# Two experts per pass, a new order of the first loads and of the last dense chunk, and buffers placed at multiples of 64 bytes, in a two-layer decoder trunk

### What does this kernel compute?

```python
def swiglu(h, w_gate, w_up, w_down):              # 1024 -> 3584 -> 1024
    return (jax.nn.silu(h @ w_gate) * (h @ w_up)) @ w_down

def moe_swiglu(h, w_router, w_gate, w_up, w_down):
    logits = (h @ w_router).astype(jnp.float32)
    top_v, top_i = lax.top_k(logits, TOP_K)       # 2 of 8
    top_p = jax.nn.softmax(top_v, axis=-1)
    combine = jnp.sum(jax.nn.one_hot(top_i, N_EXPERTS) * top_p[..., None], axis=-2)
    out = jnp.zeros_like(h)
    for e in range(N_EXPERTS):
        out = out + combine[..., e:e + 1] * swiglu(h, w_gate[e], w_up[e], w_down[e])
    return out

def reference(x, ...):
    for layer in range(DEPTH):                    # 2
        x = x + hybrid_mixer(rmsnorm(x, mix_norm_w[layer]), ...)
        h = rmsnorm(x, ffn_norm_w[layer])
        x = x + (swiglu(h, ...) if layer % 2 == 0 else moe_swiglu(h, ...))
    return rmsnorm(x, final_norm_w)
```

### What was edited?

Experts are taken in pairs. put_in is 256 columns wide and one gather fills ex_hi and ex_lo for both experts of a pair, in two halves of 16 matmuls. The joint from the even to the odd expert has no gather: the last down product of the even one comes after the odd one's first gate and up, and the even one's result is put back between the odd one's second gate units. ex_act takes both the silu and the product. At the start the order of the first loads is: first half of x, the identity alone, the norm weights, second half of x; the other constants come later. TensorE runs products of zeros while it waits, and turns the second half of x after the first product. In the last dense chunk the up product comes ahead of the down product of the chunk before, and the hidden values are turned between that chunk's two down units, into buffers of their own. The final norm weights are loaded at the end instead of ahead of the experts. Each buffer's place is rounded to 64 bytes. The core of the diff:

```diff
 
-        at = [(nc.sbuf_base + 31) // 32 * 32]
+        at = [(nc.sbuf_base + 63) // 64 * 64]
 
         def place(name, shape, dt):
             size = int(np.prod(shape[1:])) * (2 if dt == BF16 else 4)
             t = nc.alloc_sbuf_tensor_at(name, shape, dt, offset=at[0])
-            at[0] += (size + 31) // 32 * 32
+            at[0] += (size + 63) // 64 * 64
             return t
 
...
         at[0] = after_xT
         tok_hi = place("tok_hi", [P, 2, D], F32R)
         tok_lo = place("tok_lo", [P, 2, D], F32R)
         deep = place("deep", [P, RAW, UNIT], F32)
+        ex_act = place("ex_act", [P, 512], F32)
         assert at[0] <= nc.sbuf_usable_end, at[0]
         at[0] = region
-        ex_hi = place("ex_hi", [P, KT, P], F32R)
-        ex_lo = place("ex_lo", [P, KT, P], F32R)
-        ex_act = place("ex_act", [P, 512], F32)
...
+        ex_lo = place("ex_lo", [P, KT, 2 * P], F32R)
+        assert at[0] <= after_xT, at[0]
+        at[0] = norm_w_at
         exT_hi = place("exT_hi", [P, 4, P], F32R)
         exT_lo = place("exT_lo", [P, 4, P], F32R)
-        assert at[0] <= after_xT, at[0]
+        assert at[0] <= norm_w_at + D * 4, at[0]
...
-            for t in range(2):
-                sp.dma_start(res[:, t, :], x[0, t * P:(t + 1) * P, :]).then_inc(x_in[t], 16)
-            sp.dma_start(cst[:], consts).then_inc(consts_in, 16)
+            sp.dma_start(res[:, 0, :], x[0, 0:P, :]).then_inc(x_in[0], 16)
+            sp.dma_start(cst[:, 0:P], consts[:, 0:P]).then_inc(ident_in, 16)
+            sp.dma_start(norm_w[:], mix_norm_w[0:1, :].partition_broadcast(P)).then_inc(norm_w_in, 16)
+            sp.dma_start(res[:, 1, :], x[0, P:2 * P, :]).then_inc(x_in[1], 16)
 
             def load(j, src, r=0):
...
+                if q == 0:
+                    keep_warm(10)
                 turn_normed(q, 0)
                 if q:
                     pe.wait_ge(res_added, 2 * q)
                 else:
-                    turn_normed(q, 1)
+                    keep_warm(8)
                 wait_split(pe, j, 0)
                 pe.wait_ge(xT_lo_ready, 4 * q + 2)
                 half_products(0, 0)
-                if q:
-                    turn_normed(q, 1)
+                turn_normed(q, 1)
                 wait_split(pe, j + 1, 0)
                 half_products(1, 0)
...
                         deep_unit(DENSE0 + 6 + h, dnT_hi, dnT_lo, 2 * h, SUMS, False, False, i)
+                up_then_gate(DENSE0 + 32, 0, FCH - 2)
                 for h in range(2):
-                    wide_unit(DENSE0 + 38 + h, xT_hi, xT_lo, 4 * h, [2, 3])
+                    wide_unit(DENSE0 + 36 + h, xT_hi, xT_lo, 4 * h, [2, 3])
+                deep_unit(DENSE0 + 38, dnT_hi, dnT_lo, 0, SUMS, False, False)
                 turn(FCH)
+                deep_unit(DENSE0 + 39, dnT_hi, dnT_lo, 2, SUMS, False, False)
                 pe.wait_ge(dnT_hi_ready, FCH)
                 pe.wait_ge(dnT_lo_ready, FCH)
-                deep_pair(DENSE0 + 40, dnT_hi, dnT_lo, 0, SUMS)
+                deep_pair(DENSE0 + 40, last_hi, last_lo, 0, SUMS)
 
             def route():
...
+            def gather(half):
+
+                for k in range(4):
+                    o = ps[:, (6, 4)[half] + k // 2, (k % 2) * SEQ:(k % 2) * SEQ + SEQ]
+                    d = slice((4 * half + k) * P, (4 * half + k + 1) * P)
                     for t in range(2):
-                        mm(o, tok_hi[:, t, k * P:k * P + P], put_in[:, t, :], start=(t == 0), stop=False)
-                        last = mm(o, tok_lo[:, t, k * P:k * P + P], put_in[:, t, :], start=False, stop=(t == 1))
-                    if k % 4 == 3:
-                        last.then_inc(gathered_ps, 1)
+                        mm(o, tok_hi[:, t, d], put_in[:, t, :], start=(t == 0), stop=False)
+                        last = mm(o, tok_lo[:, t, d], put_in[:, t, :], start=False, stop=(t == 1))
+                last.then_inc(gathered_ps, 1)
 
             def experts(base, done):
 
-
-
-                gather(done + 1)
+                def ex_unit(j, odd, kt0, bank, r=0):
+
+                    wait_split(pe, j, r)
+                    s, slots = j % SPLIT, slice(odd * P, odd * P + P)
+                    for k in range(4):
+                        cols = slice(k * 512, k * 512 + 512)
+                        last = three(ps[:, bank, :], ex_hi[:, kt0 + k, slots], ex_lo[:, kt0 + k, slots],
+                                     w_hi[:, s, cols], w_lo[:, s, cols],
+                                     start=(kt0 == 0 and k == 0), stop=(kt0 == 4 and k == 3))
+                    last.then_inc(unit_used, 1)
+
+                def down(j, r, stop):
+                    for h in range(2):
+                        deep_unit(j + h, exT_hi, exT_lo, 2 * h, EX_SUMS, False, stop and h == 1, r)
+
+                pe.wait_ge(put_in_ready, done // 2 + 1)
+                for half in range(2):
+                    gather(half)
                 for h in range(2):
-                    pe.wait_ge(ex_lo_ready, 2 * done + h + 1)
-                    wide_unit(base + h, ex_hi, ex_lo, 4 * h, [0])
...
+                def pair_of(p, last_one):
+                    r = p * (2 * FCH)
...
+                        pe.wait_ge(ey_lo_ready, e + odd + 1)
+                        pe.wait_ge(put_back_ready, e + odd + 1)
+                        for t in range(2):
+                            for half in range(2):
+                                o, cols = ps[:, 4 + 2 * t + half, :], slice(half * 512, half * 512 + 512)
+                                mm(o, put_back[:, t * P:t * P + P], ey_hi[:, cols], start=True, stop=False)
+                                last = mm(o, put_back[:, t * P:t * P + P], ey_lo[:, cols], start=False, stop=True)
+                            last.then_inc(back_ps, 1)
+
...
+                        ex_unit(base + 2 + h, 0, 4 * h, 1, r)
+                    pe.wait_ge(res_added, e * 2 + 6)
+                    put_back_of(0)
+                    pe.wait_ge(routed, 1)
+                    open_sums([2, 3])
+                    with pe.Fori(0, FCH - 1) as i:
+                        step(base + 4, 0, f + i + 1, r + i)
+
+                    j = base + 4 + (FCH - 1) * RAW
+                    pe.wait_ge(ex_silu, f + FCH)
+                    for h in range(2):
+                        ex_unit(j + h, 1, 4 * h, 0, r)
+                    turn(f + FCH)
+                    for h in range(2):
+                        ex_unit(j + 2 + h, 1, 4 * h, 1, r)
+                    pe.wait_ge(exT_lo_ready, f + FCH)
+                    down(j + 4, r, True)
+
+                    j += RAW
+                    pe.wait_ge(ex_silu, f + (FCH + 1))
+                    ex_unit(j, 1, 0, 0, r)
+                    back_of(0)
+                    ex_unit(j + 1, 1, 4, 0, r)
+                    pe.wait_ge(res_added, e * 2 + 8)
+                    turn(f + (FCH + 1))
+                    put_back_of(1)
+                    open_sums([2, 3])
+                    for h in range(2):
+                        ex_unit(j + 2 + h, 1, 4 * h, 1, r)
+                    pe.wait_ge(exT_lo_ready, f + (FCH + 1))
+                    down(j + 4, r, False)
+
+                    with pe.Fori(0, FCH - 2) as i:
+                        step(j + RAW, 1, f + i + (FCH + 2), r + i)
+                    turn(f + 2 * FCH)
+                    if not last_one:
+                        pe.wait_ge(put_in_ready, p + (done // 2 + 2))
+                        gather(0)
+                    pe.wait_ge(exT_lo_ready, f + 2 * FCH)
+                    if not last_one:
+                        pe.wait_ge(put_back_ready, e + 2)
+                        pe.wait_ge(slot_w_ready, e + 2)
+                        gather(1)
+                    down(base + PAIR_UNITS - 2, r, True)
+                    if not last_one:
                         for h in range(2):
-                            deep_unit(base + 8 + h, exT_hi, exT_lo, 2 * h, EX_SUMS, False, False, v)
-                    turn(f + FCH)
-                    if not last_one:
-                        gather(e + (done + 2))
-                    pe.wait_ge(exT_lo_ready, f + FCH)
-                    for h in range(2):
-                        deep_unit(base + 40 + h, exT_hi, exT_lo, 2 * h, EX_SUMS, False, h == 1, r)
-                    if not last_one:
-
-                        pe.wait_ge(ex_lo_ready, e * 2 + (2 * done + 4))
-                        for h in range(2):
-                            wide_unit(base + FFN_UNITS + h, ex_hi, ex_lo, 4 * h, [0], r)
-                    pe.wait_ge(ey_lo_ready, e + (done + 1))
-                    pe.wait_ge(put_back_ready, e + (done + 1))
-                    for t in range(2):
-                        for half in range(2):
...
-                act.dma_start(norm_w[:], weights[q].partition_broadcast(P)).then_inc(norm_w_in, 16)
-
-            load_norm_w(0)
...
                         split_hi(act, DENSE0 + j, i)
                 split_hi(act, DENSE0 + 41)
-                turn(FCH)
```

(230 more changed lines are left out.)

207 lines of the change are left out of this document (92 added, 115 removed).

### What did one profiled run look like?

The page is one execution under the profiler, slowest core; times in us unless marked ns, Lnnn a source line. Parts: engine busy times, 40 slices in busy tenths (PEclk is TensorE's granted clock), DMA queues, the critical chain, the costliest instruction groups (busy, mean ns, idle before and its releaser), DMA issues.

```text
span 1808.1 us, 22905 instructions
## 1 busy us (share of the span) xinstructions
PE 1764.7 (98%) x8439; PEld 1458.2 (81%) x8439; DVE 1325.5 (73%) x946; ACT 1070.7 (59%) x820; POOL 4.6 (0%) x11
## 2 busy tenths in 40 slices
PE   7999999999989999999999999999999999999996
PEld 5898877888878988778888888888888888888884
DVE  5665565454466655668888888888888888888885
ACT  4544444334345444457767777677677677677674
POOL 0000000000000000000000000000000000000000
PEclk9999999999999999989999999999999999999998
DMA  9544555555545445849989989999999899999980
GB/s 326 182 148 159 186 163 198 187 184 190 192 133 182 153 162 186 302 154 369 366 321 366 376 316 370 341 341 378 331 358 369 320 365 369 335 366 347 336 314 25
DMA packets 207190, 486.68 MB, mean 269 GB/s; under 512 B 8572, under 2 KB 8740, under 8 KB 207140
## 3 DMA queue, kind: packets, MB, share of 16 engines
q1 hardware_dynamic: 206420, 483.41, 75.2%
q10 hardware_dynamic: 720, 2.62, 0.4%
HBM read 484.96 MB, written 1.05 MB: 269 GB/s over the span
## 4 chain that ended last, share of the span: by engine, by line
PE 95%; DVE 2%; ACT 2%; issue 0%; DMA 0%; DVEq 0%; ACTq 0%
PE ps L517 29%; PE ps L519 29%; PE ps L518 29%; PE ps L565 3%; DVE w_lo L388 1%; PE ps L871 1%; PE ps L870 1%; ACT w_hi L382 1%; DVE wide L1281 0%; PE ps L932 0%; PE ps L933 0%; PE ps L570 0%; DMA res<-in_x_dram 0%; PE ps L734 0%; PE ps L748 0%
## 5 line engine op out<-in xcount | busy, mean ns | idle before, releaser
L388 DVE TENSOR_TENSOR w_lo<-raw,w_hi 128x2048 fp32r<-128x2048 f32 x290 | 660.9, 2290 | 262.8 <-ACT w_hi L382 260.8
L382 ACT ACTIVATE w_hi<-raw 128x2048 fp32r<-128x2048 f32 x290 | 552.1, 1917 | 288.9 <-PE ps L519 287.4
L388 DVE TENSOR_TENSOR w_lo<-deep,w_hi 128x2048 fp32r<-128x2048 f32 x168 | 382.3, 2289 | 71.7 <-ACT w_hi L382 70.2
L382 ACT ACTIVATE w_hi<-deep 128x2048 fp32r<-128x2048 f32 x168 | 319.2, 1918 | 96.0 <-PE ps L519 95.8
L517 PE MATMUL ps<-w_hi,ex_hi 128*128 128x512 f32 x896 | 355.9, 397 | 0.0
L519 PE MATMUL ps<-w_hi,ex_lo 128*128 128x512 f32 x896 | 350.4, 391 | 0.0
L518 PE MATMUL ps<-w_lo,ex_hi 128*128 128x512 f32 x896 | 349.9, 390 | 0.0
L517 PE MATMUL ps<-w_hi,xT_hi 128*128 128x512 f32 x672 | 265.4, 395 | 7.4 <-DVE xT_lo L1288 4.2
L519 PE MATMUL ps<-w_hi,xT_lo 128*128 128x512 f32 x672 | 262.6, 391 | 0.0
L518 PE MATMUL ps<-w_lo,xT_hi 128*128 128x512 f32 x672 | 262.5, 391 | 0.0
L519 PEld LDWEIGHTS ps<-w_hi,ex_lo 128*128 128x128 f32 x896 | 168.7, 188 | 36.1
(11 more groups left out here) (221 smaller groups left out, 1594.5 us busy)
## 6 DMA issues: line engine op xcount, KB each, us to landing
raw<-in_w_in_dram SPq DMA_DIRECT2D x60, 1024.0 KB, 5.3
deep<-in_moe_w_gate_dram SPq DMA_DIRECT2D x56, 1024.0 KB, 7.1
deep<-in_moe_w_up_dram SPq DMA_DIRECT2D x56, 1024.0 KB, 7.1
raw<-in_moe_w_up_dram SPq DMA_DIRECT2D x56, 1024.0 KB, 7.1
raw<-in_moe_w_down_dram SPq DMA_DIRECT2D x56, 1024.0 KB, 6.1
raw<-in_moe_w_gate_dram SPq DMA_DIRECT2D x56, 1024.0 KB, 7.1
deep<-in_moe_w_down_dram SPq DMA_DIRECT2D x56, 1024.0 KB, 6.1
raw<-in_dense_w_gate_dram SPq DMA_DIRECT2D x14, 1024.0 KB, 5.1
```

The source lines that it names most:

```text
L382: nc.scalar.activation(w_hi[:, j % SPLIT, :], unit, ACT.Copy).then_inc(hi_ready, 1)
L388: nc.vector.tensor_tensor(w_lo[:, j % SPLIT, :], source(j)[0], w_hi[:, j % SPLIT, :].bitcast(F32), ALU.subtract).then_inc(lo_ready, 1)
```

### How fast was the old version?

| | |
|---|---|
| median time of 3 runs | 1806.31 us |
| the profiled execution's own time, and its span | 1809.86 us, 1808.1 us |
| TensorE (PE) busy | 1764.7 us, 98% |
| VectorE (DVE), ScalarE (ACT) busy | 1325.5 us (73%), 1070.7 us (59%) |
| share of TensorE in the chain that ended last | 95% |
| PE busy, 0 to 22 us | 8.62 us |
| PE busy, 488 to 520 us (end of the dense mixer) | 24.97 us |
| PE busy, granted clock, DMA rate, 800 to 1780 us (experts) | 979.59 us, 1.00, 344 GB/s |
| granted clock 770 to 790 us (routing and first gather) | 0.67 |
| first gather: first matmul starts, first expert product starts | 782.79 us, 788.83 us |
| ScalarE's waits in 800 to 1780 us before w_hi | 184.6 us on TensorE, none listed on a DMA |

### Faster or slower?

Change in run time: +0.6%.

The change made the kernel slower by 0.6%: 1817.56 us (median of 7 runs, 1816.57 to 1818.69) against 1806.59 us (7 runs, 1799.93 to 1809.83), a ratio of 1.006 (95% interval 1.0043 to 1.0077). The profiled execution has a span of 1815.0 us, where the one of before had 1808.1 us.

The account below looks back on a forecast made before the run. The prediction took TensorE, busy for 98% of the span, as the bound. It summed 1806.3 - 12.5 (gather) - 5.4 (dense end) - 3.5 (start) + 1.2 (pair joints) = 1786.1 us and predicted 1787 us, range 1780 to 1795 us.

Parts of the forecast that it names:

- places at multiples of 64 bytes change no time by themselves: All buffers: the 64-byte places should change no time by themselves, since engines that are not the limit use them.
- Gathering for two experts at once: Expert gathers: three wide ones take 11.5 us where seven old ones took 25 us; 12.5 us saved with the first gather included.
- the rounding of the result inside each pair: Joint inside each pair: rounding before the put-back, only partly covered by one unit of 12 products, costs 0.3 us four times.
- The first gather: Gather ahead of the first expert, at the lower clock: about 7 us where the old one took 6 us.
- The new order at the end of the dense mixer: End of the dense mixer: two down units of 5.4 us each, moved in between, cover the activation; 5.4 us saved.
- The start: Kernel start: less data ahead of the first weights, half the turning and the warm clock give back an estimated 3.5 us.
- such products keep the clock up: Kernel start: the warm clock was counted within the estimated 3.5 us; about 12 products at the lower clock had lost 2.4 us.
- The issue stalls that were the strongest way to no gain: Both loop ends in each of four pairs: 2.5 us stalls would return 20 us, giving 1806 us; same time had chance 0.03.

Follow-up runs that it names:

- run 18: Not a label of a run: the words say that TensorE had run 18 products of zeros at the start of the changed kernel, most 0.43 us apart.

### Why was the prediction wrong?

The main cause is a step that the prediction took for free: that places at multiples of 64 bytes change no time by themselves, because the engines that use them are not the limit. TensorE, which is the limit, uses them too. The rounding moved the stationary operands of the products (xT, ex, exT, dnT and others: what TensorE loads ahead of a matmul, from 349.98 us on for the one at 350.21 us in the changed kernel) by 64 bytes against the weights that stream past them (w_hi, w_lo), and the step from one product of 512 columns to the next went from 227 to 233 ns, at the same granted clock (1.00 from 800 to 1780 us). That alone made the kernel before slower by 31.3 us (1839.07 against 1807.77 us). In the changed kernel, padding that puts the distances back to multiples of 256 bytes gave 1787.57 us in place of 1817.56 us, 30.0 us less (the kernel before, run beside the two, took 1808.63 and 1806.59 us). TensorE is busy for 98% of the span, so almost nothing hides a longer step. The measured 1817.56 us are thus the old time, less some 21 us for the new order of the work, which was forecast in the main, plus some 30 us for the places, which were forecast at nothing.

The arithmetic: 6672 products at 5.3 to 6.5 ns more are 39 us. Some 6 us of it came back: all steps that start at an expert product are 952.5 us in the changed kernel and 935.9 us in the padded one, 16.6 us more where 23 were due. TensorE had lost a little at the start of each weight unit, and lost less there with the longer step: the steps just before and just after the first product of a unit exceed the ordinary one by 13.7 us in sum in the padded kernel and by 8.0 us in the changed one. The 576 products of 256 columns, whose operands change roles (xT is the moving one there), became 2.0 us faster, 118.0 in place of 121.6 ns. Summed over both traces, all products together take 30 us more with the layout of the change than with the padded one, as the measured times do (1817.56 against 1787.57 us).

One number ahead of the run could have made a reader ask what sets the step, though it says nothing of places: products of zeros in bf16 with the same 512 columns start 216 ns apart at a granted clock of 1.00 (763.8 to 766.7 us in the kernel before), the split ones 227 ns. Something other than the columns was already being paid for 6672 times, 11 ns each. No run shows what it is.

The other steps are judged against a padded changed kernel whose distances are all multiples of 256 bytes (192 bytes left free behind the constants and 256 more ahead of xT; 1787.6 us). The trace of the kernel before is of an execution of 1809.86 us. Where a second number is given, it is against the trace of the kernel before with all buffers 64 bytes further on, the same order of work at the same 227 ns, in an execution of 1802.2 us.

- Gathering for two experts at once was to save 13.5 us within the experts against seven old gathers, and the rounding of the result inside each pair to cost 0.3 us four times: 12.3 us net. It held: from the first expert product to the last put-back the padded kernel is 13.8 us shorter than the kernel before (second number 12.3 us). A gather matmul of 256 columns steps by 114 to 120 ns, one of 128 by 112 ns. Inside each pair, the two steps around the first put-back matmul are 0.37 to 0.42 us longer than ordinary ones, 1.5 us for the four.
- The first gather was to cost 1 us more at the lower clock. From its first matmul to the first expert product it took 4.5 us in the padded kernel and 6.0 us before (second number 3.6 us). The granted clock of this stretch was 0.57 before and 1.00 in the other two: at the same clock the padded kernel takes 0.9 us longer, and at the lower one the two gathers were not compared.
- The new order at the end of the dense mixer was to save 5.4 us. It saved 5.7 us between the second unit of the program and the first product of the next mixer (second number 5.5 us): the idle 1.31 and 2.48 us and the stretch at the lower clock are gone (granted 0.57 in 500 to 504 us before, 1.00 in 485 to 510 us in the padded kernel).
- The start was to give 3.5 us and gave none: the 49th product of the program starts at 30.69 us in the padded kernel and at 30.76 us before (second number 30.14 us). In the changed kernel as first measured, x came earlier (ScalarE begins on it at 4.48 in place of 6.17 us), but VectorE then waited 0.95 us for the norm weights and ScalarE 1.33 us for the first weight unit, which it now rounds ahead of xT. So xT_lo became the last thing that the first product needs, ready at 17.29 us; before, it was w_lo, ready at 17.24 us. The clock fell all the same, at 18.8 us (granted 0.66 in 17 to 22 us), although TensorE had run 18 products of zeros, most of them 0.43 us apart. That such products keep the clock up was the author's estimate, and no run shows it.
- The issue stalls that were the strongest way to no gain did not come: no matmul of the padded kernel is listed as waiting on "issue".

That the padded kernel comes out at the 1787 us forecast for the whole is partly luck. The 3.5 us of the start are missing, and the executions of the kernel before differ by up to 10 us (1799.93 to 1809.83); the second numbers above show that each of these terms is known to 1 or 2 us only.

Why it is the distance is not settled: no run shows a mechanism. The runs show that the distance between the two operands counts, modulo 256 bytes as far as five distances tell (0 and 256 fast, 227 ns; 32, 64 and 128 slow, 233.3, 233.3 and 232.6 ns). Traffic of the other engines and of DMAs is not needed for it: in the kernel before with the rounding alone, 190 steps of these products fell in moments in which DMAs, ScalarE and VectorE were all idle, and took 233.4 ns on average.

A single step does not tell, as slow steps outlast their cause by a few products. In the changed kernel with its rounding put back to 32 bytes, slow products with exT (the turned hidden values) are followed by fast ones with ex (the gathered tokens): the steps from the last slow product on are in one place 236, 224, 231, 236, 228, 233 and 230 ns before they are 227. The put-back matmuls, whose operands lie a multiple of 512 bytes apart in every kernel, show it too: with the rounding to 64 bytes alone, one group of them steps by 231, 236, 228, 233 and 231 ns behind slow expert products, then by 226 and 227; in the kernel before, every step of the seven groups that have no wait ahead of them is 226 or 227 ns. In the padded kernel the same unevenness follows a product that is held up ahead of a put-back: at 1657.73 us, behind a step of 538 ns, the steps are 335, 229, 233, 236, 224, 231, 236, 228, 233 and 230 ns before one of 227. Why it takes some products to settle is open.

### What carries over to other kernels?

Where TensorE is the limit, compare the median step from start to start of the commonest matmul before anything else: a change of 6 ns there was worth 30 us, more than all scheduling of this change together. For fp32r products of 512 columns, keep the stationary buffers at a distance from the moving ones that is a multiple of 256 bytes (227 ns here, against 232.6 to 233.3 ns at the three other distances that were run), and check it whenever a buffer's size or the rounding changes; a stricter alignment of each buffer does not keep it (64 bytes in place of 32 cost the kernel before 31.3 us). Other types and widths have to be measured: with 256 moving columns the sign was the other way (121.5 ns at a multiple of 256, 118.0 ns at 64 past it). Measure a change of layout apart from a change of order, or one hides the other.

### What did the runs show of the hardware?

- For fp32r products of 128x128 by 512 columns, the step was 227 ns with the stationary operand at a distance of 0 or 256 modulo 512 bytes from the moving one, 233.3 ns at 64 past a multiple of 256, 233.3 ns at 32, and 232.6 ns at 128. The absolute place made no difference: all buffers 64 bytes further on gave 1805.93 against 1807.77 us.
- With 256 moving columns and the roles exchanged, the sign is the other way: 121.5 ns on average at a multiple of 256, 118.0 ns at 64 past it (576 products).
- A gather matmul with twice the columns cost little more: 114 to 120 ns at 256 columns, 112 ns at 128.
- Behind slow products or one that was held up (538 ns), several steps of fast products (six in the first sequence given above) lay between 224 and 236 ns before they settled at 227 ns.
